# Small projection groups of a streamed attention stage, moved into the middle of large groups and into the other PSUM bank

### What is the reference?

```python
h = rmsnorm(x, g_mix_pre[layer])            # y = x * rsqrt(mean(x*x) + 1e-6) * g
proj = h @ w_in[layer]
fq, fk, fv, fgate, dq, dk, dv = jnp.split(proj, split_points, axis=-1)
log_f = jax.nn.log_sigmoid((fgate + b_f[layer]).astype(jnp.float32))
c = jnp.cumsum(log_f, axis=-1)
...
s = jnp.einsum('bhqd,bhkd->bhqk', qi, k).astype(jnp.float32) * scale
s = s + ci[..., :, None] - c[..., None, :]
s = jnp.where(key_pos[None, :] <= q_pos[:, None], s, -jnp.inf)
p = jax.nn.softmax(s, axis=-1)
o = jnp.einsum('bhqk,bhkd->bhqd', p.astype(v.dtype), v)
```

### Which lines change?

The small groups St, RT and SF no longer stand between large groups (G, K and V, each of eight steps) but between the fourth and the fifth step of one: SF in the middle of K2, St of the next block in the middle of V0, RT of the next block in the middle of V3. Large groups alone alternate between the two banks; a small group ("guest") takes the bank that the large group around it doesn't use, and so does a turned output TO, which need not keep clear of a large group any more. St becomes one step with both its matmuls. The weights by which steps are spread over units change to match. VectorE and ScalarE take the groups in the order in which their last steps stand. The matmuls themselves are the same.

```diff
--- before.py
+++ after.py
@@ -362,35 +362,35 @@
         fin_at = {u: f for f, u in enumerate(fin_u)}
         fetch_at = {(fin_u[0] - 30 if f == 0 else fin_u[f - 1] + 1): f for f in range(NFIN)}
         mm_at, done_at = {}, {}
-        STEPS = {"St": 2, "RT": 1, "G": 8, "K": 8, "SF": 1, "V": 8, "TO": 1}
-        WEIGHT = {"St": 22, "RT": 30, "G": 10, "K": 22, "SF": 35, "V": 22}
+        STEPS = {"St": 1, "RT": 1, "G": 8, "K": 8, "SF": 1, "V": 8, "TO": 1}
+        WEIGHT = {"St": 55, "RT": 40, "G": 10, "K": 22, "SF": 35, "V": 22}
 
         def spread(first, units, seq):
-            total, n = sum(STEPS[k] * WEIGHT[k] for k, _, _ in seq), 0
-            for k, b, i in seq:
-                for kc in range(STEPS[k]):
-                    u = first + n * units // total
-                    mm_at.setdefault(u, []).append((k, b, i, kc))
-                    n += WEIGHT[k]
+            total, n = sum(WEIGHT[k] for k, _, _, _ in seq), 0
+            for k, b, i, kc in seq:
+                u = first + n * units // total
+                mm_at.setdefault(u, []).append((k, b, i, kc))
+                n += WEIGHT[k]
                 done_at[k, b, i] = u
 
-        spread(slot_first[1] - 14, 2, [("St", 0, 0)])
+        def group(k, b, i, guest=None):
+            steps = [(k, b, i, kc) for kc in range(STEPS[k])]
+            return steps[:4] + [(*guest, 0)] + steps[4:] if guest else steps
+
+        spread(slot_first[1] - 14, 2, [("St", 0, 0, 0), ("RT", 0, 0, 0)])
         for s in range(1, 1 + NSLOT):
             seq = []
             for b in (2 * (s - 1), 2 * (s - 1) + 1):
-                seq += [("RT", b, 0), ("G", b, 0), ("K", b, 0), ("K", b, 1), ("K", b, 2), ("SF", b, 0), ("K", b, 3), ("V", b, 0)]
-                seq += [("St", b + 1, 0)] if b + 1 < NB else []
-                seq += [("V", b, 1), ("V", b, 2), ("V", b, 3)]
+                more = b + 1 < NB
+                seq += group("G", b, 0) + group("K", b, 0) + group("K", b, 1) + group("K", b, 2, ("SF", b, 0)) + group("K", b, 3)
+                seq += group("V", b, 0, ("St", b + 1, 0) if more else None) + group("V", b, 1) + group("V", b, 2)
+                seq += group("V", b, 3, ("RT", b + 1, 0) if more else None)
             spread(slot_first[s], slot_first[s + 1] - slot_first[s], seq)
         for f in range(NFIN):
             u = min(fin_u[f] + 5, NU)
-            while any(0 < kc for _, _, _, kc in mm_at.get(u, ())[:1]):
-                u += 1
             mm_at.setdefault(u, []).insert(0, ("TO", f, 0, 0))
             done_at["TO", f, 0] = u
-        items_at = {}
-        for it, u in done_at.items():
-            items_at.setdefault(u, []).append(it)
+        items_at = {u: [(k, b, i) for k, b, i, kc in steps if kc == STEPS[k] - 1] for u, steps in mm_at.items()}
 
 
         bank_of, before = {}, {}
@@ -398,10 +398,12 @@
         for u in range(NU + 1):
             for k, b, i, kc in mm_at.get(u, ()):
                 if kc == 0:
-                    bank = 1 - bank
-                    bank_of[k, b, i] = bank
-                    before[k, b, i] = holder[bank]
-                    holder[bank] = (k, b, i)
+                    if STEPS[k] > 1:
+                        bank = 1 - bank
+                    at = bank if STEPS[k] > 1 else 1 - bank
+                    bank_of[k, b, i] = at
+                    before[k, b, i] = holder[at]
+                    holder[at] = (k, b, i)
             for d in pd_at.get(u, ()):
                 bank_of["D", d, 0] = 1 - bank
                 before["D", d, 0] = holder[1 - bank]
@@ -873,9 +875,8 @@
                 if k == "St":
                     if first:
                         e.wait_ge(v_xs, 2 * (b + 1))
-                    mm = e.matmul(bank, ONESB, XSQ[:, kc, :], start=first, stop=last)
-                    if last:
-                        mm.then_inc(t_st, 1)
+                    e.matmul(bank, ONESB, XSQ[:, 0, :], start=True, stop=False)
+                    e.matmul(bank, ONESB, XSQ[:, 1, :], start=False, stop=True).then_inc(t_st, 1)
                 elif k == "RT":
                     e.wait_ge(a_rstd, b + 1)
                     for j in range(4):
```

### Where does the old version spend its time?

One profiled execution on the slowest core, in us unless ns is written; L12 is line 12 of the kernel. 1 busy time (PEld: TensorE's weight loads), 2 busy tenths in 40 slices (PEclk: granted clock), 3 DMA queues, 4 the chain that ended last, 5 costly groups with the idle time before them and its releaser, 6 DMA issues.

```text
span 2693.2 us, 57045 instructions; the slowest of 8 cores (2674.1 to 2693.2 us)
## 1 busy us (share of the span) xinstructions
PE 2333.7 (87%) x20500; PEld 1178.1 (44%) x20500; DVE 1143.3 (42%) x1537; ACT 1614.3 (60%) x2147; POOL 383.1 (14%) x252
## 2 busy tenths in 40 slices
PE   4999959999999999899888898988547988979896
PEld 1344425545555555445444454444313433334342
DVE  3334311433434434556545455555354353443522
ACT  2321137688888888777776777768536536446411
POOL 3432012122122122112111121100000000000000
PEclk9999979999999999999998999999778998989998
DMA  9952060343345454344341322104302344343353
GB/s 200 186 106 61 26 130 35 56 78 70 68 80 93 82 104 88 66 88 75 66 82 21 76 67 37 61 17 141 100 27 70 97 139 122 102 162 105 119 169 115
DMA packets 180508, 241.61 MB, mean 90 GB/s; under 512 B 47632, under 2 KB 127888, under 8 KB 179344
## 3 DMA queue, kind: packets, MB, share of 16 engines
q1 hardware_dynamic: 107088, 155.62, 18.9%
q0 software_dynamic: 47808, 76.06, 17.6%
q10 hardware_dynamic: 25344, 6.29, 1.1%
HBM read 261.22 MB, written 63.73 MB: 121 GB/s over the span
## 4 chain that ended last, share of the span: by engine, by line
PE 73%; DVE 9%; issue 6%; ACT 5%; DMA 4%; SPq 1%; POOL 1%; DVEq 0%; ACTq 0%; POOLq 0%
PE psall L779 11%; PE psall L900 10%; PE psall L862 9%; PE psall L908 8%; PE psall L668 5%; PE psall L1571 5%; PE psall L1546 5%; PE psall L1557 4%; PE psall L675 4%; DMA arena<-xT 1%; PE psall L1489 1%; PE psall L754 1%; PE psall L895 1%; DVE arena L1760 1%; PE psall L784 1%
## 5 line engine op out<-in xcount | busy, mean ns | idle before, releaser
L1012 ACT ACTIVATE arena<-psall 128x1024 bf16<-128x1024 f32 x960 | 959.5, 1025 | 170.2 <-PE psall L779 147.9
L862 PEld LDWEIGHTS psall<-arena 128*128 128x128 bf16 x8256 | 382.1, 100 | 229.5 <-issue 58.8
L779 PE MATMUL psall<-arena 64*128 64x512 bf16 (+3 forms) x2112 | 418.1, 392 | 36.5 <-ACT arena L1012 23.9
L862 PE MATMUL psall<-arena 128*128 128x65 bf16 x8256 | 416.5, 196 | 25.6 <-DVE arena L1223 20.2
L900 PE MATMUL psall<-arena 128*128 128x512 bf16 x960 | 303.8, 400 | 13.5 <-DVE arena L1292 9.7
L908 PE MATMUL psall<-arena 128*128 128x512 bf16 x960 | 292.4, 388 | 3.3 <-DVE arena L1373 2.7
L1427 POOL TENSOR_TENSOR arena<-arena 128x4096 bf16<-128x4096 bf16 x30 | 210.2, 7008 | 189.8 <-PE psall L876 171.6
L668 PE MATMUL psall<-arena 128*128 128x512 bf16 (+1 forms) x800 | 180.5, 386 | 31.9 <-ACT arena L933 30.9
L1546 PE MATMUL psall<-arena 128*128 128x512 bf16 x704 | 179.3, 401 | 31.6 <-DMA arena<-Wg_b 18.9
L997 ACT ACTIVATE arena<-psall 128x1024 f32<-128x1024 f32 x96 | 98.3, 1024 | 127.4 <-PE psall L744 81.5
L1571 PE MATMUL psall<-arena 128*128 128x512 bf16 x704 | 164.5, 384 | 10.2 <-DVE arena L1814 6.6
(11 more groups left out here) (176 smaller groups left out, 2693.6 us busy)
## 6 DMA issues: line engine op xcount, KB each, us to landing
arena<-xT POOLq DMA_DIRECT2D x42, 1024.0 KB, 10.8
arena<-Wg_b SPq DMA_DIRECT2D x88, 256.0 KB, 2.6
arena<-Wu_b SPq DMA_DIRECT2D x88, 256.0 KB, 2.6
arena<-Wd_b SPq DMA_DIRECT2D x176, 128.0 KB, 2.1
CAP_s<-arena SPq DMA_DIRECT2D x56, 260.0 KB, 2.8
arena<-w SPq DMA_DIRECT2D x4, 2048.0 KB, 18.1
arena<-DV_s SPq DMA_DIRECT2D x16, 512.0 KB, 6.7
arena<-x_own SPq DMA_DIRECT2D x16, 512.0 KB, 7.9
```

The lines of the kernel that those rows point to most:

```text
L779: mm = e.matmul(S_ps[u % 2][:, 512 * hh + c0:512 * (hh + 1)], KX[s % 2][rows, hp, 128 * kt:128 * (kt + 1)], q, start=True, stop=(s >= 2))
L862: mm = e.matmul(O_ps[:, 512 * hh + 65 * t:512 * hh + 65 * (t + 1)], PT[n % 4][:, 512 * hh + 128 * t:512 * hh + 128 * (t + 1)], VX[s % 2][: ...
L1012: e.activation(out=PT[n % 4], in_=S_ps[u % 2], func=AF.Exp).then_inc(a_exp, 1)
```

### How long did it take before?

| | |
|---|---|
| time, median of 3 runs | 2697.59 us (2691.4 to 2736.34) |
| profiled execution, its own time | 2694.8 us |
| its span (slowest core, number 4) | 2693.2 us; all cores 2674.1 to 2693.2 |
| TensorE busy, matmuls | 2333.7 us, 87% of the span |
| ScalarE busy | 1614.3 us, 60% |
| VectorE busy | 1143.3 us, 42% |
| mean granted TensorE clock, core 4 | 0.940 |
| scores L779 / values L862 / keys L900 / value projection L908 | 418.1 / 416.5 / 303.8 / 292.4 us busy |

### What did the forecast say?

TensorE was taken to bound the stretch from about 400 to 1950 us, so only gaps could be won: 34 us saved less 10 us back, a gain of 24 us from 2697.6 to 2674 us, range 2655 to 2695.

### Faster or slower?

The kernel now needs 0.56% less time.

With the small groups inside the large ones the kernel takes 2678.64 us (median; before 2695.83 us in the same set of runs). The ratio is 0.9944, 95% interval 0.992 to 0.9967: 17 us less by the medians and 15 us by the ratio, against the 24 us forecast. The kernels are compared by these and by the lengths of stretches in their profiled executions.

What follows compares the result with a forecast made beforehand.

Steps and rivals of the forecast that it cites:

- the 24 us forecast: Whole kernel: 34 us of TensorE gaps removed, 10 us counted back, so 24 us gained from 2697.6, giving 2674 us.
- the gate's gaps: Gate's first matmul, behind RT, waits for V3's evacuation on VectorE: 29.8 us in 29 gaps for 30 blocks, to go.
- four steps let every guest be evacuated in time: Inside large groups: the host's four remaining steps, about 1.6 us of matmuls, let the guest be evacuated before the next group.
- RT's and SF's own waits: RT adds 2.4 us and SF 1.9 us, waiting for the bank of the large group just ended; counted as removable.
- what is given back: Dilated items waiting for guests' evacuations, above all SF's four VectorE operations, and less slack for ScalarE: 10 us back.
- the 34 us that were to go: TensorE gaps before gate, RT and SF: 29.8, 2.4 and 1.9 us, together 34 us, nearly all expected to go.
- The dilated items' wait for value evacuations: Dilated items beside the running bank: 19.1 us of waits, some cured where a small group stood last, some replaced.
- TensorE's waits for ScalarE ahead of the scores: Streamed stage: ScalarE gets less slack, so not all of the gain reaches the end; no separate size given.
- The strongest rival outcome of the forecast: Late evacuations of 90 guests stop TensorE: 45 us new waits against 34 saved, about 2715 us; no separate chance given.

### Why was the prediction right, and where it was too hopeful?

- **The main cause of the measured gain is the turned scale's place (RT).** Before the change RT and the gate projection stood behind the last value group, and the gate's first matmul waited until VectorE had evacuated that group: 29.8 us in 29 gaps, 3.1 us of it behind a turned output. The prediction said that these gaps would go, in a stage that TensorE bounds. They went, but for 1.1 us. With only RT (and the turned outputs) as a guest, TensorE's gaps in the streamed stage fell by 30.2 us, the stage by 45.6 us and the time to 2654.6 and 2655.0 us in two runs. With none of the three moved, but all weights new, the ratio was 1.0034 (0.9996 to 1.0072), the gate's gaps were still 28.0 us, and the stage was 55.9 us longer than with RT moved. So it is the move, and not the new spread of steps. A second part of what the move did under the new spread is not in the forecast: on core 1 the key groups' wait for copies of dilated items was 26.1 us without it and 4.7 us with it (10.0 us before the change).

- **The step that was too hopeful: four steps let every guest be evacuated in time.** For RT's evacuation they do: no gap of the next group behind it is left. The decay sums (SF) need four small operations on VectorE, and when they land VectorE is at the next block's squares and the choice of queries until 2 us later (from 681.66 to 685.47 us in one case, when the sums were complete at 683.45 us). The key group behind them waited 12.4 us in 14 gaps in the whole change. When the squares were summed one group earlier, that wait vanished from the first part of the stage (10.7 us), and the ratio to the kernel before was 0.9876 (0.9838 to 0.9913) instead of 0.9944. The forecast also let every guest find its bank free, and counted RT's and SF's own waits (2.4 and 1.9 us) as won. They were 3.1 us (2.1 us of it a single wait for ScalarE) and 5.3 us after the change, and St's, which had none, 4.5 us: dilated items and turned outputs use the guests' bank as well.

- **The term that was mis-sized: what is given back.** The prediction put 10 us on dilated items that meet guests, above all SF. Those behind SF alone waited 13.7 us in 6 gaps, and with the 12.4 us of the key group this makes 26 us of new waits against the 34 us that were to go. The dilated items' wait for value evacuations, which was to be cured in part, grew from 19.1 to 27.4 us. TensorE's waits for ScalarE ahead of the scores, which the forecast took to be a loss, fell from 30.2 to 22.6 us. SF as a guest beside RT lengthened the part of the stage with dilated items from 806.5 to 823.0 us, most of the 23.3 us by which all three together were longer than RT alone. Not foreseen at all was the time order of the squares on GpSimd: the sum of squares (St) inside a value group releases them just when VectorE begins a multiply of a dilated item, which then takes 8.1 us in place of 1.2, three to six times on a core. In the whole change the core with six of them needed 844.0 us for that part, cores with three about 824 us. St as a guest beside RT cost only 0.5 us all the same (807.0 us), as behind V0 it had stretched five multiplies on each core to 4.4 us, and none of those was left; beside RT and SF it cost 6.8 us (823.0 to 829.8). The part with dilated items won 7.2 us in all (837.0 to 829.8 us) where RT alone won 30.5 us.

- **Missing from the sum in the other direction: TensorE's granted clock.** The forecast counted gaps only. On the six cores of each kernel with complete records the stage of the changed kernel shortened by 18.4 us: 12.7 us in gaps (150.3 to 137.6 us) and 5.7 us in busy time for the same matmuls. In the part without dilated items the granted clock was 0.980 after and 0.958 before. So the gaps, by which the 24 us were reckoned, brought 12.7 us, about half, and a term that was not in the sum brought the measured 17 us (15 us by the ratio, 0.9944, 0.992 to 0.9967) nearer to the forecast than its own terms are. The direction and the mechanism of the gate's gaps held; that the size came this close is in part luck.

- **The strongest rival outcome of the forecast**, a loss because the guests' evacuations come late and stop TensorE, came in part: late evacuations are the 26 us behind SF, but they did not outweigh the gate's gaps. SF moved alone did make the kernel slower, 1.0095 (1.0071 to 1.0119), and not by that mechanism: its key group hardly waited (0.6 us) and no dilated item waited for it. The new spread of steps, with no group moved, already made the part with dilated items 9.8 us longer than before; SF adds 11.2 us to it, of which gaps explain 2.2. The rest is a lower granted clock (0.932 in place of 0.942) whose reason stays open.

### What carries over to other kernels?

Where large and small accumulation groups take turns in two banks, a small group between two large ones makes the next large one need the bank of a group that has only just ended. That costs a gap when the small group is over before that evacuation is: here 29.8 us behind RT, but before the change only 2.7 us in the value groups, behind St, and 0.7 us in the key groups, behind SF (8.2 us there with RT moved). A small group inside a large one, in the other bank, removes it. Move only those guests whose evacuation is short and whose place in the evacuating engine's in-order queue is free: here one of the three moves alone made the stage 45.6 us shorter, and all three together only 17.6 us. Then read what the moved group releases elsewhere, as the squares on GpSimd here.

### What did the runs show of the hardware?

A VectorE multiply with both inputs in SBUF did not get on while GpSimd squared the next block out of SBUF. The multiply of a dilated item takes 1.22 us (median). Beside the case of 8.09 us above, where both began together (7.01 us of GpSimd, then about 1.1 us), there are five on each core of the kernel before that met GpSimd halfway and took 4.45 us; one, timeline of core 1:

```profile
1113.08 7.01 POOL L1427 TENSOR_TENSOR arena<-arena 128x4096 bf16<-128x4096 bf16 x1 [6.13 <-PE psall L876]
...
1116.71 4.45 DVE L1281 TENSOR_TENSOR arena<-arena 128x1024 bf16<-128x1024 f32 x1 [0.59 <-ACT arena L997]
```

GpSimd ends at 1120.09 us and the multiply 1.07 us later, at 1121.16. It also goes the other way. In the kernel after, core 4, three times GpSimd's operation that began together with a multiply was the one that took longer:

```profile
1535.70 8.10 POOL L1428 TENSOR_TENSOR arena<-arena 128x4096 bf16<-128x4096 bf16 x1 [9.26 <-PE psall L879]
1535.70 1.23 DVE L1282 TENSOR_TENSOR arena<-arena 128x1024 bf16<-128x1024 f32 x1 [1.00 <-ACT arena L998]
...
1540.97 1.10 DVE L1302 TENSOR_TENSOR arena<-arena,psall 128x512 f32<-128x512 f32 x1 [1.61 <-PE psall L834]
...
1542.66 2.22 DVE L1282 TENSOR_TENSOR arena<-arena 128x1024 bf16<-128x1024 f32 x1 [0.60 <-ACT arena L998]
```

The multiply took its 1.23 us and GpSimd 1.09 us more than its 7.01; the next multiply ended 1.08 us after GpSimd. An addition with one of its inputs in PSUM (L1302) ran in between at its usual 1.1 us. The Trainium skill, "SBUF — State Buffer", section "SBUF: two separate sides", says of the port pair that the two engines share: "The shared pair is an exclusive lock, not a bandwidth split"; an operation of VectorE with two SBUF inputs and one of GpSimd that reads SBUF exclude each other for a whole instruction. The traces agree in these cases, at 8.09, 4.45 and 8.10 us. A VectorE operation with a single SBUF input was held up as well: the first step of the choice of queries (L1208) takes 0.48 us, and the 14 of 28 that met the squares in the kernel before, core 1, took 1.76 to 5.99 us and ended 0.27 to 0.29 us after GpSimd.

The second is that fewer gaps went with a higher granted clock where RT was moved: with RT alone 0.975 and 0.967 in the two stretches, 0.958 and 0.948 before, and 15.5 us less busy time for the same matmuls. It does not hold throughout: SF alone and no guest have the same gaps (155.9 and 156.7 us of the stage), and clocks of 0.953 and 0.932 against 0.958 and 0.942.
